# A position for every step of the first stage, pair of tiles by pair

## Chip, cores and metric

The program runs on all 8 cores of one Trainium2 chip, each core computing one of the 8 batch entries with the same instructions. The metric is device time in microseconds (us) of the slowest core. A core has TensorE (PE, with its weight loads as PEld), VectorE (DVE), ScalarE (ACT), GpSimd (POOL), and SyncE (SP), which here issues the loads. Each engine works through its own list of instructions in order; semaphores make one wait for another.

## Reference

One layer with three token mixers. What the stage in question computes is the top of it:

```python
h = rms_norm(x, g_norm)                     # x: 2048 tokens x 1024
proj = h @ w_in                             # w_in: 1024 x 7912, split into 14 parts
q_i = partial_rope(q_i, cos_a, sin_a)       # indexer queries, 8 heads x 64
k_i = partial_rope(k_i, cos_a, sin_a)       # indexer keys, 64
index = sum over heads of relu(q_i . k_i) * w_i     # w_i: 8 weights for a token
idx = top_k(index, 256)                     # for every query, causal
# then attention over the chosen keys, a latent attention, a cross-attention
# into 256 memory tokens, gates, merge and output projection
```

## The kernel before, in words

A core holds its 2048 tokens as 16 tiles of 128 rows; 2 further tiles are the memory tokens. The kernel is a row of stages with a barrier of all engines behind each. The change touches the first stage alone, which weaves six parts:

- **constants** (`const_stage`): four small loads, then on DVE 17 small operations that make the angles' turns, then two sines on ACT (`act_const`, line 198) into SIN and COS.
- **rows** (`rows_stage`): for tiles 0 to 17, SP loads the rows into a ring of six buffers (xin, line 351); ACT squares them and sums (377), and for every second tile takes Ln and Exp of the two sums (380, 382), which gives the scales rs; DVE scales the rows to bf16 (rb, 397); PE turns the tile by eight matmuls with the identity (364); ACT or DVE copies the result out of PSUM into hT or memT (387 on ACT, 402 on DVE). `evac_on_act` says which: every third tile goes to ACT, the others to DVE.
- **tables** (`tables_stage`): POOL makes CI and SI from SIN and COS (416 to 418).
- **first weights** (`first_weights_stage`): SP loads five pieces of w_in (283), one for the index keys (72 columns) and four of 128 columns for the index queries; POOL multiplies each by the norm's gain into bf16 (290).
- **index keys** (`index_keys_stage`), by pairs of tiles, eight pairs: PE projects (16 matmuls of 72 columns, line 312), DVE takes the weights w_i out (wall, 493) and rotates (494 to 499), ACT makes their absolute values (480), PE transposes (472), ACT copies to kiT (483).
- **index queries** (`index_queries_stage`), by the same pairs: PE projects (16 matmuls of 512 columns, line 312), DVE multiplies by the absolute weights, first the part to rotate (iqrf, 586), then the rest (iqhb, 589), POOL rotates (600 to 607), PE transposes in two halves (562), ACT copies each half to qiT (574).

In the order of an engine, what the parts give it is merged by `weave`. Each part is a generator that yields after each step how far it has come, from 0 to 1, and `part(stage, lo, hi)` stretches that over its own stretch of one common scale; the part with the smallest position goes next. So the order within an engine is fixed when the program is built, and an engine that waits for a semaphore holds up all that stands behind it in that order. A line that is worth seeing, as it is before:

```python
run(part(const_stage(), -0.3, 0.13), part(rows_stage(pk), 0.0, 0.85),
    part(tables_stage([(CI, SI, 0, 8, None)]), 0.14, 0.15),
    part(first_weights_stage(pk), 0.05, 0.25),
    part(index_keys_stage(...), 0.38, 1.13), part(index_queries_stage(...), 0.40, 1.15))
```

By these stretches PE turns tiles 0 to 6 before it projects the first keys and queries, and SP issues in the order: constants, tiles 0 and 1, keys' weights, tile 2, then a piece of the queries' weights and a tile by turns.

Behind the first stage's barrier comes the stage of index scores. Nothing of it starts earlier.

Of the kernel before, what the change touches and what calls it, by code (L numbers as in the profile page):

```python
# [14 lines left out]
D = 1024  # L15
# [17 lines left out]
def build_program():  # L33
# [24 lines left out]
    with ExitStack() as es:  # L58
# [26 lines left out]
        def weave(parts):  # L85
            left = [[lo, k, gen, lo, hi] for k, (gen, lo, hi) in enumerate(parts)]
# [57 lines left out]
        def const_stage():  # L144
# [48 lines left out]
            def act_const():  # L193
                act.wait_ge(ident_ready.s, 2)
                yield 0.95
# [79 lines left out]
        def first_weights_stage(st):  # L275
# [4 lines left out]
            def sp_first():  # L280
                for m, (name, s0, n) in enumerate(parts):
                    src, c0 = W[name][:2]
                    sp.dma_start(out=buf[m][:, :, 0:n], in_=src[0:1024, c0 + s0:c0 + s0 + n].rearrange("(kc p) n -> p kc n", p=128)).then_inc(first_ld[m].s, 16)
                    yield (m + 1) / 5

            def pool_first():
                for m, (name, s0, n) in enumerate(parts):
# [6 lines left out]
                    yield (m + 1) / 5  # L294
# [33 lines left out]
        def evac_on_act(u):  # L328
            return u % 3 == 0

        def wait_hT(e, i):

            k = sum(evac_on_act(x) for x in range(i + 1))
            e.wait_ge(rx_act.s, k)
            if i + 1 > k:
                e.wait_ge(rx_dve.s, i + 1 - k)

        def rows_stage(st):
# [7 lines left out]
            def sp_rows():  # L346
                for t in range(N):
                    if t >= NX:
                        sp.wait_ge(rx_bf.s, t - NX + 1)
                    src = x_d[t * 128:(t + 1) * 128, :] if t < NT else mem_d[(t - NT) * 128:(t - NT + 1) * 128, :]  # L350
                    sp.dma_start(out=xin[t % NX][:], in_=src).then_inc(rx_ld[t % NX].s, 16)  # L351
                    yield (t + 1) / (N + 3)

            def pe_rows():
                for t in range(N + 3):
                    u = t - 3
                    if u >= 0:
                        if u == 0:
                            pe.wait_ge(ident_ready.s, 2)
                        pe.wait_ge(rx_bf.s, u + 1)  # L360
                        if u >= 2:
                            wait_hT(pe, u - 2)
                        for b in range(8):
                            inst = pe.matmul(pairs[2 + u % 2][:, b // 4, (b % 4) * 128:(b % 4 + 1) * 128], lhsT=rb[u % 3][:, b * 128:(b + 1) * 128], rhs=identb[:, :], start=True, stop=True)
                        inst.then_inc(rx_tr.s, 1)
                    yield (t + 1) / (N + 3)
# [6 lines left out]
            def act_rows():  # L373
                for t in range(N + 3):
                    if t < N:
                        act.wait_ge(rx_ld[t % NX].s, 16 * (t // NX + 1))
                        n = ac_inc(act.activation(out=sq[t % 2][:], in_=xin[t % NX][:], func=AF.Square, accum_out=ss[:, t:t + 1]))
                        if t % 2 == 1:
                            act.wait_ge(ac.s, n)
                            n = ac_inc(act.activation(out=rs[:, t - 1:t + 1], in_=ss[:, t - 1:t + 1], func=AF.Ln, bias=epst[:], scale=1.0 / D))  # L380
# [1652 lines left out]
```

## Time and profile before

| | us |
|---|---|
| median of 3 runs (lowest to highest) | 1355.52 (1354.83 to 1356.85) |
| profiled execution, time | 1356.36 |
| profiled execution, span of the slowest core (core 5) | 1355.1 |
| spans of the eight cores | 1346.7 to 1355.1 |
| busy on core 5: PE, DVE, ACT, POOL | 1115.0, 920.4, 867.9, 364.7 |
| mean granted TensorE clock of the cores | 0.932 to 0.939 of full speed |
| end of the first stage on core 5 | about 97.8 |

Busy time is how long an engine had an instruction in work; matmuls are pipelined, so that busy groups of them overlap by some tenths of a microsecond. The granted clock is a share of full speed. All times of single instructions below are from core 5, counted from the start of its span.

### The profile page before, as it was taken

How to read it: one execution, taken by the hardware profiler on the slowest of the kernel's cores; microseconds unless marked ns; L12 is line 12 of the kernel's file. 1: busy time of each engine (PE TensorE's matmuls, PEld its weight loads, DVE VectorE, ACT ScalarE, POOL GpSimd, SP SyncE). 2: the span in 40 equal slices, each digit the busy share in tenths (PEclk: the TensorE clock that was granted, in tenths of full speed). 3: DMA queues.
4: the chain of work that ended last, by engine and by line, in shares of the span. 5: the costliest groups of instructions: out<-in, count | busy, mean ns of one | idle time of the engine just before them, and what ended most of it. 6: DMA issues, size and time to landing. Idle time of an engine off the chain costs nothing.

```text
span 1355.1 us, 23189 instructions; the slowest of 8 cores (1346.7 to 1355.1 us)
## 1 busy us (share of the span) xinstructions
PE 1115.0 (82%) x6637; PEld 502.0 (37%) x6637; DVE 920.4 (68%) x1349; ACT 867.9 (64%) x1396; POOL 364.7 (27%) x630
## 2 busy tenths in 40 slices
PE   1778888998947978889896666889978699999999
PEld 1432333443314432222362333333324244444434
DVE  5658888998986657777576674687564756676433
ACT  5537887998984668899764655989946822222200
POOL 3243342253343561000134364000000413243200
PEclk9999998999976988999997886999988999999999
DMA  8303220224343010000023311000001435445755
GB/s 251 108 14 92 70 64 1 83 75 130 117 128 94 1 37 15 1 1 1 21 48 101 87 63 63 1 1 1 1 0 32 109 98 151 132 133 152 221 172 201
DMA packets 138682, 104.09 MB, mean 77 GB/s; under 512 B 18112, under 2 KB 120640, under 8 KB 138304
## 3 DMA queue, kind: packets, MB, share of 16 engines
q1 hardware_dynamic: 129920, 86.87, 23.0%
q10 hardware_dynamic: 8640, 15.73, 3.4%
q8 instruction: 59, 0.97, 0.3%
q14 instruction: 63, 0.52, 0.1%
HBM read 82.63 MB, written 19.92 MB: 76 GB/s over the span
## 4 chain that ended last, share of the span: by engine, by line
PE 56%; ACT 13%; issue 12%; DVE 12%; DMA 3%; POOL 2%; SPq 1%; ACTq 1%; DVEq 0%; POOLq 0%
PE bank L312 34%; PE bank L993 6%; ACT sb_pT L928 4%; PE bank L1007 3%; PE bank L1016 2%; ACT sb_scr L1265 2%; PE bank L1181 2%; DVE sb_scr L1218 2%; DMA sb_stg<-w_in 2%; PE bank L1167 2%; PE bank L1018 1%; ACT sb_rec L931 1%; DMA sb_xin<-x 1%; SPq L351 1%; PE bank L1548 1%
## 5 line engine op out<-in xcount | busy, mean ns | idle before, releaser
L928 ACT ACTIVATE sb_pT<-bank 128x1024 bf16<-128x1024 f32 (+1 forms) x336 | 285.9, 911 | 31.8 <-PE bank L993 17.3
L312 PE MATMUL bank<-sb_wb,sb_hT 128*128 128x512 bf16 (+3 forms) x1024 | 195.6, 349 | 18.5 <-POOLq L79 9.4
L1319 DVE TENSOR_SCALAR_CACHE_REDUCE sb_scr<-sb_irow,sb_bmid 128x384 bf16<-128x384 f32 (+2 forms) x144 | 170.0, 1245 | 13.4 <-POOL sb_bmid L1282 11.4
L1265 ACT ACTIVATE sb_scr<-sb_irow,sb_bmid 128x2048 bf16<-128x2048 f32 (+4 forms) x80 | 133.6, 1670 | 9.5 <-POOL sb_bmid L1293 8.5
L263 POOL TENSOR_TENSOR sb_wg<-sb_stg,sb_gk 128x1024 bf16<-128x1024 f32 x24 | 48.4, 2030 | 322.9 <-DMA sb_stg<-w_in 234.1
L312 PEld LDWEIGHTS bank<-sb_wb,sb_hT 128*128 128x128 bf16 x1024 | 93.4, 101 | 105.4 <-issue 29.9
L312 PE MATMUL bank<-sb_hT,sb_wg 128*128 128x512 bf16 x544 | 130.2, 383 | 0.0
L939 DVE TENSOR_TENSOR sb_pT<-sb_pT,sb_maskT 128x1024 bf16<-128x1024 bf16 (+3 forms) x160 | 96.5, 623 | 46.2 <-ACT sb_pT L928 45.1
L1904 ACT ACTIVATE sb_sg<-bank 128x512 f32<-128x512 f32 x68 | 40.6, 597 | 133.1 <-PE bank L312 133.1
L312 PE MATMUL bank<-sb_yT,sb_wbn 128*128 128x512 bf16 x384 | 95.2, 382 | 6.5 <-DVEq L79 3.4
L993 PE MATMUL bank<-sb_qbT,sb_kbT 96*128 96x512 bf16 (+3 forms) x320 | 87.5, 355 | 14.2 <-ACT sb_pT L928 12.4
L263 POOL TENSOR_TENSOR sb_wb<-sb_stg,sb_gk 128x1024 bf16<-128x1024 f32 (+1 forms) x42 | 79.9, 1906 | 67.4 <-DMA sb_stg<-w_in 49.1
L1929 DVE SCALAR_TENSOR_TENSOR sb_tmpf<-sb_sg,bank 128x512 f32<-128x512 f32 x64 | 43.9, 686 | 73.0 <-PE bank L312 69.6
L1201 ACT ACTIVATE sb_scr<-bank 128x1024 bf16<-128x1024 f32 (+3 forms) x86 | 76.8, 917 | 22.3 <-PE bank L1167 21.4
L312 PE MATMUL bank<-sb_hT,sb_wb 128*128 128x512 bf16 x384 | 84.7, 379 | 5.1 <-ACT sb_kiT L820 4.8
L1007 PE MATMUL bank<-sb_pT,sb_vbu 128*128 128x512 bf16 (+3 forms) x320 | 86.5, 353 | 2.2 <-DVE sb_et L960 2.0
L1218 DVE TENSOR_SCALAR sb_scr<-bank 128x1024 bf16<-128x1024 f32 (+3 forms) x66 | 70.2, 1081 | 13.6 <-PE bank L1167 11.5
L312 PEld LDWEIGHTS bank<-sb_hT,sb_wg 128*128 128x128 bf16 x544 | 53.6, 99 | 65.5 <-issue 2.2
L993 PE MATMUL bank<-sb_qaT,sb_kaT 64*128 64x512 bf16 (+3 forms) x320 | 59.9, 367 | 20.5 <-ACT sb_pT L928 19.0
L1016 PE MATMUL bank<-sb_pT,sb_qiT 128*64 128x512 bf16 (+3 forms) x320 | 62.1, 383 | 2.9 <-DVE sb_pT L939 2.4
L1167 PE MATMUL bank<-sb_kiT,sb_qiT 64*64 64x512 bf16 (+3 forms) x608 | 53.4, 376 | 12.9 <-DVE sb_scr L1218 8.2
L951 DVE RECIPROCAL sb_rec<-bank 64x512 f32<-64x512 f32 x12 | 40.3, 3357 | 32.3 <-PE bank L1007 32.3
(248 smaller groups left out, 1985.9 us busy)
## 6 DMA issues: line engine op xcount, KB each, us to landing
sb_stg<-w_in SPq DMA_DIRECT2D x64, 512.0 KB, 4.3
sb_xin<-x SPq DMA_DIRECT2D x16, 512.0 KB, 8.9
out<-sb_oo ACTq DMA_DIRECT2D x32, 256.0 KB, 4.5
ga<-sb_maskT SPq DMA_DIRECT2D x28, 256.0 KB, 2.2
sb_hg<-ga ACTq DMA_DIRECT2D x28, 256.0 KB, 3.2
sb_stg<-w_br SPq DMA_DIRECT2D x24, 256.0 KB, 3.2
sb_stg<-w_mem SPq DMA_DIRECT2D x8, 512.0 KB, 3.7
sb_stg<-w_out SPq DMA_DIRECT2D x8, 512.0 KB, 4.5
```

The costliest lines, as they stand in the source:

```text
L263: pool.tensor_tensor(out=dst_ap, in0=stg[k][:, 0:kch, 0:n], in1=gain[:, 0:kch].unsqueeze(2).to_broadcast([128, kch, n]), op=ALU.mult).then ...
L312: inst = pe.matmul(ps_ap, lhsT=lhs_of(kc), rhs=rhs_of(kc), start=(kc == 0), stop=(kc == kch - 1))
L928: act.activation(out=pT[n % NP][:, :, lo:hi], in_=pairs[n % 2][:, :, lo:hi], func=AF.Exp, scale=float(scale)).then_inc(at_p.s, 1)
L939: dve.tensor_tensor(out=pT[n % NP][:, :, lo:hi], in0=pT[n % NP][:, :, lo:hi], in1=mask.unsqueeze(1).to_broadcast([128, 2, hi - lo]), op=AL ...
L993: inst = pe.matmul(ps[:, h, lo:hi], lhsT=kT_of(2 * b + h)[:, j * 128:(j + 1) * 128], rhs=qT_of(2 * b + h)[:, c * 512 + lo:c * 512 + hi], s ...
L1007: inst = pe.matmul(po[:, h, lo:hi], lhsT=vals[:, j, b, 64 * h:64 * h + 128], rhs=p_[:, h, lo:hi], start=start, stop=stop, skip_group_check ...
L1016: pe.matmul(po[h * 64:(h + 1) * 64, 0, lo:hi], lhsT=vals[:, j, 2 * b + h, :], rhs=p_[:, h, lo:hi], start=start, stop=stop, skip_group_chec ...
L1167: inst = pe.matmul(pairs[n % 3][o:o + 64, y, 0:w], lhsT=qiT[h * 64:(h + 1) * 64, hp, i * 128 + y * 64:i * 128 + (y + 1) * 64], rhs=kiT[h * ...
L1201: act.activation(out=rt[n % NR][:, :, 0:w], in_=pairs[n % 3][:, :, 0:w], func=AF.Relu).then_inc(ix_ra.s, 1)
L1218: dve.tensor_scalar(out=rt[n % NR][:, :, 0:w], in0=pairs[n % 3][:, :, 0:w], scalar1=0.0, scalar2=None, op0=ALU.max).then_inc(ix_rd.s, 1)
L1265: act.activation(out=ja[m % 2][:, 0:(i + 1) * 128], in_=row(i), func=AF.Sign, bias=mid[:, c:c + 1], scale=-1.0, accum_out=cnt[:, c:c + 1]) ...
L1319: dve.tensor_scalar(out=jv[r][:, 0:(i + 1) * 128], in0=row(i), scalar1=mid[:, c:c + 1], scalar2=0.0, op0=ALU.is_ge, op1=ALU.add, accum_out ...
```

## The change

The parts of the first stage yield the position of their next step instead of a share of their own length. The scale counts pairs of tiles: step t.0 projects the keys of pair t, t.3 its queries, and so on, and `part(..., None, None)` takes positions as they are. The rows' stage is split in two parts, `rows` (loads, squares, scaling, PE's transposes) and `turned` (the copies out of PSUM), and each of those gets positions of its own. The core of the diff:

```diff
 def weave(parts):
-    left = [[lo, k, gen, lo, hi] for k, (gen, lo, hi) in enumerate(parts)]
+    left = []
+    for k, (gen, lo, hi) in enumerate(parts):
+        if lo is None:
+            left.append([next(gen), k, gen, 0.0, 1.0])
+        else:
+            left.append([lo, k, gen, lo, hi])
...
 def act_const():
     act.wait_ge(ident_ready.s, 2)
-    yield 0.95
+    yield 1.053
...
 def sp_first():
+    yield -8.0
     for m, (name, s0, n) in enumerate(parts):
...
-        yield (m + 1) / 5
+        yield -8.0
 def pool_first():
+    yield -1.0
...
 def evac_on_act(u):
-    return u % 3 == 0
+    return u % 2 == 1
 def wait_hT(e, i):
     k = sum(evac_on_act(x) for x in range(i + 1))
...
+def wait_tile(e, i):          # waits for tile i's own engine alone
...
 def sp_rows():
+    yield -9.0
     for t in range(N):
+        if t == 2:
+            yield -7.0
...
+def turned(u, base):
+    if u == 2:
+        return base + 0.3
+    return u // 2 - 1 + base + 0.4 * (u % 2)
 def pe_rows():
+    for u in range(N):
+        yield turned(u, 0.2) if u > 1 else -1.1
...
+def act_squares():
+    for m in range(N // 2):
+        yield m - 1.85
...
+def act_turned():
+    for u in range(1, N, 2):
+        yield turned(u, 0.25) if u > 1 else -1.0
...
+def dve_scaled():
+    for v in range(N):
+        yield v // 2 - 1.5 + 0.4 * (v % 2)
...
+def dve_turned():
+    for u in range(0, N, 2):
+        yield turned(u, 0.3) if u > 0 else -1.05
...
 def pe_keys():
+    yield -0.5
     w = pe_weight("ki")
     for t in range(N):
-        wait_hT(pe, 2 * t + 1)
+        yield t + 0.0                    # projection; waits for each tile by itself
...
+        yield t + 0.4                    # transpose
 def act_keys():      # absolute weights at t + 0.12, copy to kiT at t + 0.45
 def dve_keys():      # waits for the tables at -0.05, then t + 0.1; signs at N + 0.0
...
 def pe_queries():
+    yield -0.4
     w = pe_weight("qi")
     for t in range(N + 1):
+        yield t + 0.3                    # projection of pair t
...
-        yield (t + 0.3) / (N + 1)
+        yield t + 0.65                   # transpose of pair t - 1, first half
...
-            yield (t + 0.75 + 0.25 * half) / (N + 1)
+            if half == 0:
+                yield t + 1.05           # second half
 def act_queries():   # copies to qiT at t + 0.7 and t + 1.1
 def dve_queries():   # at v + 0.6
...
-run(part(const_stage(), -0.3, 0.13), part(rows_stage(pk), 0.0, 0.85), part(tables_stage([(CI, SI, 0, 8, None)]), 0.14, 0.15),
-    part(first_weights_stage(pk), 0.05, 0.25), part(index_keys_stage(...), 0.38, 1.13), part(index_queries_stage(...), 0.40, 1.15))
+rows, turned = rows_stage(pk)
+run(part(const_stage(), -12.0, -1.6), part(rows, None, None), part(turned, None, None), part(tables_stage([(CI, SI, 0, 8, None)]), -0.9, -0.8),
+    part(first_weights_stage(pk), None, None), part(index_keys_stage(...), None, None),
+    part(index_queries_stage(...), None, None))
```

The instructions of the stage are the same ones before and after, except that tiles 1, 5, 7, 11, 13 and 17 are now copied out by ACT, which DVE copied, and tiles 0, 6 and 12 by DVE, which ACT copied; ACT copies 9 of the 18 tiles instead of 6.

## Rows read from the trace of the kernel before

**Rows 1.** Busy time by stretch: start:end and length, then each engine's busy time

```profile
0.00:36.34 36.34, 6.87 (x56) 5.48 (x57) 19.10 (x36) 19.60 (x35) 11.46 (x12) 1.00 0.85 247
36.34:97.80 61.46, 47.15 (x426) 28.51 (x424) 38.12 (x104) 27.55 (x62) 21.78 (x40) 0.96 0.18 53
```

**Rows 2.** Waits from 0 to 36.3: total us, times, longest

```profile
PE bank L364 <- DVE sb_rb L397: 25.8, 6, 15.0
```

**Rows 3.** Stretches from one projection of queries to the next, columns as in rows 1

```profile
43.35:55.19 11.84, 8.53 (x90) 6.25 (x91) 9.49 (x21) 6.17 (x17) 5.05 (x9) 0.89 0.49 144
...
82.38:88.23 5.85, 4.85 (x44) 2.67 (x42) 2.41 (x10) 1.75 (x5) 2.57 (x6) 1.00 0.01 3
```

**Rows 4.** Instructions in order of time, PE and DVE, one pair: start, us, what

```profile
62.53 3.62 PE L312 MATMUL bank<-sb_wb,sb_hT 128*128 128x512 bf16 x16
...
66.39 0.49 DVE L586 TENSOR_TENSOR sb_iqrf<-bank,sb_bst 128x128 f32<-128x128 f32 x2 [1.67 <-PE bank L312]
...
67.73 0.98 DVE L397 TENSOR_SCALAR sb_rb<-sb_xin,sb_rs 128x1024 bf16<-128x1024 f32 x1
...
69.07 0.61 PE L364 MATMUL bank<-sb_identb,sb_rb 128*128 128x128 bf16 x8 [0.68 <-DVE sb_rb L397]
69.54 3.61 PE L312 MATMUL bank<-sb_wb,sb_hT 128*128 128x512 bf16 x16
```

**Rows 5.** The same view: transposes of PE, and ACT's copy between two of them

```profile
72.99 0.27 PE L472 MATMUL bank<-sb_identb,sb_kxhb 128*128 128x128 bf16 x2
...
73.33 0.61 PE L364 MATMUL bank<-sb_identb,sb_rb 128*128 128x128 bf16 x8
...
80.63 0.59 ACT L574 ACTIVATE sb_qiT<-bank 128x512 bf16<-128x512 f32 x1
...
81.36 0.38 PE L562 MATMUL bank<-sb_identb,sb_iqhb 128*128 128x128 bf16 x4 [0.89 <-ACT sb_qiT L574]
```

**Rows 6.** The same view, ACT: a tile's copy, and a square with Ln and Exp

```profile
61.87 1.01 ACT L387 ACTIVATE sb_hT<-bank 128x1024 bf16<-128x1024 f32 x1
...
62.77 0.59 ACT L574 ACTIVATE sb_qiT<-bank 128x512 bf16<-128x512 f32 x1
...
67.11 1.06 ACT L377 ACTIVATE sb_sq<-sb_xin 128x1024 bf16<-128x1024 f32 x1
...
68.85 0.58 ACT L574 ACTIVATE sb_qiT<-bank 128x512 bf16<-128x512 f32 x1
```

**Rows 7.** The same view, the stage's beginning: tile 3, the queries' weights, tile 5

```profile
17.26 1.06 ACT L377 ACTIVATE sb_sq<-sb_xin 128x1024 bf16<-128x1024 f32 x1 [0.81 <-DMA sb_xin<-x]
...
18.48 1.28 ACT L380 ACT_TABLE_LOAD   x1
...
20.47 1.34 DVE L397 TENSOR_SCALAR sb_rb<-sb_xin,sb_rs 128x1024 bf16<-128x1024 f32 x1 [4.04 <-ACT sb_rs L382]
...
22.94 2.42 POOL L290 TENSOR_TENSOR sb_wb<-sb_first,sb_gk 128x1024 bf16<-128x1024 f32 x1
...
25.01 1.06 ACT L377 ACTIVATE sb_sq<-sb_xin 128x1024 bf16<-128x1024 f32 x1 [2.70 <-DMA sb_xin<-x]
```

**Rows 8.** Stretches of the stage: last columns are PE's clock, DMA's share, GB/s

```profile
12.00:15.00 3.00, 0.01 (x1) 0.05 (x2) 2.79 (x5) 1.96 (x4) 0.63 (x1) 1.00 1.03 276
```

**Rows 9.** Instructions in order of time: the first projections, and keys' small steps

```profile
36.34 5.34 PE L312 MATMUL bank<-sb_wb,sb_hT 128*128 128x72 bf16 x32
...
76.77 0.16 DVE L493 COPY sb_wall<-bank 128x16 f32<-128x16 f32 x1
...
77.02 0.22 ACT L480 ACTIVATE sb_bst<-sb_wall 128x16 f32<-128x16 f32 x1 [1.57 <-DVE sb_wall L493]
```

**Rows 10.** A stretch in which the granted clock fell, columns as in rows 8

```profile
52.00:56.00 4.00, 3.70 (x39) 3.25 (x40) 3.20 (x9) 2.98 (x7) 1.38 (x3) 0.57 0.70 243
```

**Rows 11.** The last pair's weighting on DVE, and DVE's first instruction behind the barrier

```profile
91.93 0.49 DVE L586 TENSOR_TENSOR sb_iqrf<-bank,sb_bst 128x128 f32<-128x128 f32 x2 [2.50 <-PE bank L312]
...
97.80 1.78 DVE L1380 COPY sb_maskT<-sb_tri 128x128 bf16<-128x128 bf16 x1 [3.05 <-ACTq L79]
```

More of the change, by code:

```diff
@@ L351, in sp_rows @@
                     sp.dma_start(out=xin[t % NX][:], in_=src).then_inc(rx_ld[t % NX].s, 16)
-                    yield (t + 1) / (N + 3)
+            def turned(u, base):
+                if u == 2:
+                    return base + 0.3
+                return u // 2 - 1 + base + 0.4 * (u % 2)
             def pe_rows():
[L355 to L366, printed above, removed]
+                for u in range(N):
+                    yield turned(u, 0.2) if u > 1 else -1.1
+                    if u == 0:
+                        pe.wait_ge(ident_ready.s, 2)
+                    pe.wait_ge(rx_bf.s, u + 1)
+                    if u >= 2:
+                        wait_tile(pe, u - 2)
+                    for b in range(8):
+                        inst = pe.matmul(pairs[2 + u % 2][:, b // 4, (b % 4) * 128:(b % 4 + 1) * 128], lhsT=rb[u % 3][:, b * 128:(b + 1) * 128], rhs=identb[:, :], start=True, stop=True)
+                    inst.then_inc(rx_tr.s, 1)
             def evac_views(u):
@@ L390, in dve_rows @@
-            def dve_rows():
-                for t in range(N + 3):
-                    v = t - 2
-                    if 0 <= v < N:
-                        dve.wait_ge(rx_rs.s, v // 2 + 1)
-                        if v >= 3:
-                            dve.wait_ge(rx_tr.s, v - 2)
-                        dve.tensor_scalar(out=rb[v % 3][:], in0=xin[v % NX][:], scalar1=rs[:, v:v + 1], scalar2=None, op0=ALU.mult).then_inc(rx_bf.s, 1)
-                    u = t - 3
-                    if u >= 0 and not evac_on_act(u):
-                        dve.wait_ge(rx_tr.s, u + 1)
-                        dst, src = evac_views(u)
-                        dve.tensor_copy(out=dst, in_=src).then_inc(rx_dve.s, 1)
-                    yield (t + 1) / (N + 3)
@@ L405, in rows_stage @@
-            return {"sp": sp_rows(), "pe": pe_rows(), "act": act_rows(), "dve": dve_rows()}, lambda: None
+                    act.wait_ge(ac.s, n)
+                    n = ac_inc(act.activation(out=rs[:, t - 1:t + 1], in_=ss[:, t - 1:t + 1], func=AF.Ln, bias=epst[:], scale=1.0 / D))
+                    act.wait_ge(ac.s, n)
+                    act.activation(out=rs[:, t - 1:t + 1], in_=rs[:, t - 1:t + 1], func=AF.Exp, scale=-0.5).then_inc(rx_rs.s, 1)
+            def act_turned():
+                for u in range(1, N, 2):
+                    yield turned(u, 0.25) if u > 1 else -1.0
+                    act.wait_ge(rx_tr.s, u + 1)
+                    dst, src = evac_views(u)
+                    act.activation(out=dst, in_=src, func=AF.Copy).then_inc(rx_act.s, 1)
```

60 lines of the change are left out of this document (31 added, 29 removed).

## Prediction

> **What bounds the kernel now.** The diff touches only the first stage, so I read the profile there. The stretches come first [rows 1]: up to 36.34 us PE is busy for 6.87 us, and from there to the stage's end at 97.80 for 47.15 of 61.46. So there is a beginning in which PE hardly works and a second part in which it is the fullest engine, but has holes. The waits of the beginning [rows 2] say that PE waits for scaled rows, 25.8 us in six waits: what it turns comes at the pace of the loads. But tiles 0 and 1 are turned before tile 2 is scaled at 20.47 [rows 7], and the first projection starts at 36.34 [rows 9], since the order puts seven tiles' transposes and all the queries' weights ahead of it.
>
> The stretches between projections [rows 3] then show the second part: 11.84 us for one pair at its start, 5.85 us for the last ones, for which no tile is left to turn. In between a pair takes 7.01 us: queries' projections start at 62.53 and 69.54 [rows 4]. The chain of waits inside those 7.01 us is in the same rows. Projection to DVE's weighting 3.86 us (62.53 to 66.39), weighting until DVE is free for the scaling of the next tile 1.34 (66.39 to 67.73), scaling to PE's transpose 1.34 (to 69.07), transpose to projection 0.47. That sums to 7.01, so it is the whole chain: the scaling of a tile stands on DVE behind the weighting, and PE's projection stands behind that tile's transpose. Neither PE nor DVE is full; their order makes the pace.
>
> **The change, part by part.** Its instructions are the same, so its price or gain is one of order. I take the new positions, sort them for each engine, and walk the result with the durations of the rows. What comes out for PE: tiles 0 and 1, the waits for both weights, then per pair t: keys t, second half of queries' transposes t-2, tile 2t+2, queries t, keys' transposes t, tile 2t+3, first half of transposes t-1. ACT per pair: second half's copy, absolute weights t, squares of tiles 2t+4 and 2t+5, keys' copy t, copy of tile 2t+3, first half's copy t-1. DVE per pair: keys t, copy of tile 2t+2, scaling of 2t+4, weighting t, scaling of 2t+5. In pair 0 the scaling of tile 4 thus stands ahead of the copy of tile 2 and of weighting 0.
>
> *SP's queue.* The five first weights now go ahead of tile 2. Tile 3 becomes the ninth of the large loads; before, the eighth (third piece of the queries' weights) was in use on POOL at 22.94 us and the tenth (tile 5) released ACT at 25.01 [rows 7]. The bytes ahead of it are the same kind, so tile 3 should land between the two: A = 23.5 us, where before it came at 17.26. The bound below is 22.9. The bound above: the five weights in one run have small rows; should they flow at two thirds of the 276 GB/s of the mixed stretch [rows 8], their 2.4 MB take 12.9 us instead of 8.6, and A is 27.8. The row nearest to it is the mixed one, so I stay at 23.5. SP issues no more loads than before and is held by nothing new, as tiles 2 to 5 need no freed buffer.
>
> *Sines.* They stand on ACT behind the first pair's Exp and ahead of the copy of tile 1, where ACT waits for tile 2 anyway. All of DVE's turns go ahead of its first scaling, which puts that scaling at about 15.2 us, 1 us later by my walk; the copy of tile 1 is then done at about 19, and ACT has over 2 us left until tile 2. So cost nothing; were that cover gone, they would cost two sines and a table load, 1.28 [rows 7] plus about 1. The number of table loads stays three; one still stands between tile 3's square and its Ln.
>
> A table switch in that place is where the Trainium skill would charge more. The row shows the load at 18.48 with 1.28 us and the scaling of tile 2 following at 20.47 [rows 7]. ScalarE: Activation LUTs, What ACT_TABLE_LOAD costs, puts a switch at 1283 ns of load plus about 1380 ns of drain, 2.66 us in all. By it the first scaling, and the result, would be up to 1.4 us later, 1346.5 instead of 1345.1; the trace agrees with the load and has no room there for the drain.
>
> *Weights and tables on POOL.* The last piece lands one place before tile 2, at about 20, and POOL needs 1.9 to 2.4 us [rows 7]: queries' weights ready at 22.5, tables at 24.4. The keys' step 0 on DVE comes behind the scaling of tile 3, at A + 4.6 = 28.1, so both are covered by about 4 us. Should the weights be late by more, all behind moves with them.
>
> *From tile 3 to queries 1.* From A: square, square's end, table load, Ln, Exp, scaling of tile 2 at A + 3.2 (17.26 to 20.47) [rows 7]; scaling of tile 3, then keys' step 0, 0.7 each; absolute weights 0.25 after it and 0.12 for the handover to the squares of tile 4 [the short row in rows 9 is of this size]; square of tile 4 1.05 and then from tile 5's square to the scaling 1.9, the same 3.2 without the 1.28 of table load. So tile 4 is scaled from A + 8.0. Then DVE: that scaling 0.75, copy of tile 2 1.15, weighting 0 of which the bank is free after 1.34 [rows 4] plus a handover 0.15: queries 1 can start at A + 11.4. PE has turned tile 2 and 3 and projected keys 1 by then, with pauses of 3 us, so I add what the first projections show: 5.34 us [rows 9] for the 32 matmuls which take 4.1 in a run, 1.2 more. Queries 1 at A + 12.6 = 36.1. Before it was 43.35.
>
> *A pair.* The weighting no longer stands between projection and transpose. The longest chain I find: tile 2t+1's transpose to ACT's copy 0.71 (0.61 and a handover 0.1), that copy until ACT takes the next 0.90 [rows 6], first half's copy until PE's second half 0.73 [rows 5], both halves' and keys' transposes on PE together 0.34 [rows 5], next tile's transpose to projection 0.47 [rows 4], projection to keys' transpose 3.45 (69.54 to 72.99) [rows 4, 5]. Sum 6.60. ACT's own load: 0.90 + 1.21 + 0.48 for the three copies, 0.1 for the absolute weights, 2.8 for the squares with Ln and Exp (1.05 + 1.74) [rows 6], 0.3 keys' copy: 5.8, under the sum. A ring through DVE: squares' scale to scaling, weighting, scaling, keys' step, absolute weights, squares: 0.2 + 0.75 + 1.34 + 0.9 + 0.25 + 0.1 + 2.8 = 6.3, near it. So the bound below is 6.60 and the one above the 7.01 of before; the scaling took 0.98 beside POOL [rows 4] against the 0.75 I use, which is where a tenth comes in, and I take 6.7. Six steps, from queries 1 to queries 7: 40.2. No pair is now without tiles to turn, so the cheap pairs of 5.85 [rows 3] are gone; that is in the sum.
>
> *The end.* From queries 7 to DVE's weighting 3.86, from there to the first instruction behind the barrier 5.87 (91.93 to 97.80) [rows 11]: 9.7.
>
> *The clock.* Before, PE's granted clock fell once inside the stage, 16 us after the projections began, to a mean 0.57 in 4 us, that is mostly to 1.2 GHz, half of the full 2.4 [rows 10]; 4 x 0.43 = 1.7 us is what it can cost, 1.3 where PE also waits. I count one such fall again, 1.3; none is the bound below, two the one above.
>
> Sum: 36.1 + 40.2 + 9.7 + 1.3 = 87.3 against 97.8, a gain of 10.5 us. Behind the barrier the same work follows, which I leave as it is. The profiled execution took 1356.36, so 1345.9; it is 0.8 above the median of 1355.52, against which I get 1345.1.
>
> **The rivals.** Within 0.2% (2.7 us) a measurement of this kernel can hardly tell a change from none.
>
> *Weights first starve the tiles.* With A at 27.8 all the rest shifts by 4.3, as tile 3 is at the head of the chain: gain 6.2, 1349.3. For it: PE waited 25.8 us for rows [rows 2], and the loads bind there. Against: the mixed rate. Chance 0.12.
>
> *ACT sets the pace.* It gets nine tile copies for six, with squares in front of keys' copy. If the squares come so late that the copy of the odd tile does by 0.6 in each pair, the pair takes 7.3 instead of 6.7: 3.6 us, 1348.7. For it: its 5.8 us leave 0.8, and absolute weights wait for DVE. Chance 0.15.
>
> *Given back by the clock.* A denser PE may see the clock fall more often here and in the stage of scores behind it. Five or six more falls of 1.7 eat 8.5 to 10 us: within 0.2%, about 1354.5. For it: 0.93 mean clock over the kernel. Against: the gain is in waits of the beginning, where PE stays mostly idle. Chance 0.08.
>
> *The change doesn't do what it says*, the new order resting on the same chain as before at 7.01 with queries 1 at 43 as before, and the cheap pairs gone: that would be 43.4 + 42.1 + 9.7 = 95.2, 2.6 less, 1352.9. Chance 0.04.
>
> *A ring of engines closes once per pair* (the slower side). Projection, weighting, scaling, keys' step, absolute weights, squares, keys' copy, tile's copy, first half's copy, second half's transpose, tile's transpose, projection: 3.86 + 1.34 + 0.9 + 0.25 + 0.1 + 2.8 + 0.3 + 0.9 + 0.73 + 0.23 + 0.47 = 11.9 us. In my walk it spans two pairs, 5.9 each, and hides. If a wait ties it to one pair it decides at once: the stage ends later than before from a pair of (97.8 - 36.1 - 9.7 - 1.3) / 6 = 8.45 us. Bound in half of the pairs (three of 11.9, three of 6.7) it gives 55.8 for 40.2, 15.6 more, 1360.7. For it: the 11.84 of one pair before [rows 3], which is of this kind. Against: each of its waits is for the pair before by the positions. Chance 0.06.
>
> **How the numbers follow.** Forecast 0.55, the five rivals 0.12, 0.15, 0.08, 0.04, 0.06. The forecast's own range: below A = 22.9, 6.60 a pair and no fall, 0.6 + 0.6 + 1.3 = 2.5 less, 1342.6, and 1.5 for falls of the clock elsewhere, 1341; above 7.01 a pair (1.9) and a second fall (1.3), 1348.3. To take in the two rivals that gain less, up to 1349.3, and each with a fall more, it goes to 1352. That leaves out the clock's and the ring's, and half of the fourth: 0.16. Faster by over 0.2%: 0.55 + 0.12 + 0.15 and a little of the fourth, 0.84. Slower 0.07, the ring and a little of the clock's; the same 0.09.
>
> **What would show it.** DVE's first scaling near 15.2 and tile 2's near 26.7. PE's first projection at about 22.5, under 1 us behind the queries' weights; queries 1 at about 36; six steps of about 6.7 up to queries 7 at about 77.6; the barrier near 87. ACT waits for loads until 23.5 and for PE before each odd tile's copy; PE waits for ACT ahead of the second half's transposes, no longer for DVE's scaling. PE waiting for the copy of an odd tile ahead of keys, or keys' transposes waiting over 1 us for the projection's end, would show ACT as the pace. What makes the prediction wrong is A over 26, a pair over 7.3, or a stage that ends at 87 while the total doesn't follow.

## The result, and the profile after

The changed kernel takes 1349.0 us in the median of five runs, the kernel before 1355.6 (1354.83 to 1356.85). Two of the five ran with one die disturbed and are left out of the ratio; the others took 1345.74, 1346.66 and 1349.0. The ratio is 0.9932, 95% interval 0.9918 to 0.9946, so the change is worth 9.2 us (7.3 to 11.1) of 1355.6. The forecast was 1345.1, that is 10.4 less than 1355.52, in a range of 1341 to 1352.

The profiled execution took 1346.66, its slowest core, 3, has a span of 1344.7. I read the stage on all eight cores and give means over them, since single cores differ by 2 us or more in when their loads land. The stage's end is where SP issues its first load behind the barrier.

| mean of 8 cores, us | before | after |
|---|---|---|
| tile 3's square on ACT ("A") | 17.4 | 27.1 (25.3 to 29.2) |
| first projection of PE | 36.0 | 25.6 |
| queries 1 on PE | 43.8 | 38.8 |
| end of the stage | 97.5 | 89.9 (87.7 to 91.9) |
| all behind it | 1253.3 | 1251.1 |
| span | 1350.8 | 1341.0 |

So the stage gives 7.6 of the 9.8 by which the mean span is shorter. The other 2.2 lie behind the barrier, where both kernels do the same work. The kernels below have 1248.6 to 1252.3 there, and single cores 1244 to 1258. The 1253.3 of the kernel before is from one execution and lies above all of these; in run 10 the mean span over six executions is 11.3 below that of nine executions of the kernel before, where the stage gives 8.0. So it stays open whether the 2.2 are scatter or an effect of the change.

Of the changed kernel, core 3: the stretches that answer to [rows 1, 3, 10], each engine's busy time, then the granted clock, DMA's share and GB/s.

```profile
0.00:26.26 26.26, 2.02 (x16) 1.58 (x17) 14.75 (x27) 7.22 (x11) 9.87 (x10) 1.00 0.83 198
26.26:90.42 64.16, 51.90 (x464) 30.51 (x464) 41.59 (x108) 43.09 (x89) 23.51 (x43) 0.97 0.36 110
39.08:47.24 8.16, 7.43 (x58) 4.02 (x59) 6.39 (x19) 4.98 (x11) 4.12 (x8) 0.82 0.49 148
73.71:80.31 6.60, 5.87 (x61) 3.68 (x59) 4.99 (x14) 5.18 (x12) 2.86 (x6) 1.00 0.00 0
15.00:21.00 6.00, 1.97 (x16) 1.55 (x16) 6.00 (x4) 0.94 (x2) 4.50 (x3) 1.00 0.86 203
...
39.00:42.00 3.00, 2.92 (x7) 1.02 (x8) 2.85 (x8) 1.99 (x4) 2.01 (x4) 0.50 0.50 134
```

The beginning is 10 us shorter than in [rows 1], and PE is busy for 2.02 us in it. The second part is a little longer than before (64.16 against 61.46) and holds more work. Its six steps from queries to queries are 8.16, 6.66 and four times 6.60; the dear 11.84 and the cheap 5.85 of [rows 3] are both gone. The last row but one is where the forecast missed: between 15 and 21 us the loads flow at 203 GB/s, on the eight cores at 198 to 224. Before, the same six microseconds had 285 to 306 on every core. What these rates are made of stands under the loads below.

The same core, instructions in order of time, from the loads to the second projection of queries ([rows 7, 9]).

```profile
15.21 4.69 DVE L416 TENSOR_SCALAR sb_rb<-sb_xin,sb_rs 128x1024 bf16<-128x1024 f32 x2
...
24.02 1.89 POOL L297 TENSOR_TENSOR sb_wb<-sb_first,sb_gk 128x1024 bf16<-128x1024 f32 x1 [1.48 <-DMA sb_first<-w_in]
...
26.26 6.84 PE L319 MATMUL bank<-sb_wb,sb_hT 128*128 128x72 bf16 x32 [5.20 <-POOLq L300]
26.40 1.06 ACT L397 ACTIVATE sb_sq<-sb_xin 128x1024 bf16<-128x1024 f32 x1 [4.22 <-DMA sb_xin<-x]
...
27.74 1.06 ACT L397 ACTIVATE sb_sq<-sb_xin 128x1024 bf16<-128x1024 f32 x1 [0.19 <-DMA sb_xin<-x]
...
28.97 1.28 ACT L399 ACT_TABLE_LOAD   x1
...
30.97 1.42 DVE L416 TENSOR_SCALAR sb_rb<-sb_xin,sb_rs 128x1024 bf16<-128x1024 f32 x2 [9.94 <-ACT sb_rs L401]
...
32.30 0.17 DVE L517 COPY sb_wall<-bank 128x16 f32<-128x16 f32 x1
...
32.68 1.04 ACT L397 ACTIVATE sb_sq<-sb_xin 128x1024 bf16<-128x1024 f32 x1
...
35.72 0.75 DVE L416 TENSOR_SCALAR sb_rb<-sb_xin,sb_rs 128x1024 bf16<-128x1024 f32 x1 [2.40 <-ACT sb_rs L401]
...
37.52 0.48 DVE L614 TENSOR_TENSOR sb_iqrf<-bank,sb_bst 128x128 f32<-128x128 f32 x2
...
39.08 5.09 PE L319 MATMUL bank<-sb_wb,sb_hT 128*128 128x512 bf16 x16
```

The steps come in the order that the forecast walked. Tiles 2 and 3 are waited for as DMA (26.40, 27.74); then table load, Ln, Exp, both scalings at 30.97, keys' step 0 at 32.30, tile 4's square at 32.68, its scaling at 35.72, weighting 0 at 37.52, queries 1 at 39.08. That is 11.3 us from tile 3 on this core, 11.7 in the mean.

A pair in the steady part, the same core ([rows 4 to 6]).

```profile
60.50 3.62 PE L319 MATMUL bank<-sb_wb,sb_hT 128*128 128x512 bf16 x16
...
63.95 0.28 PE L495 MATMUL bank<-sb_identb,sb_kxhb 128*128 128x128 bf16 x2
64.06 0.61 PE L384 MATMUL bank<-sb_identb,sb_rb 128*128 128x128 bf16 x8
...
64.77 1.02 ACT L408 ACTIVATE sb_hT<-bank 128x1024 bf16<-128x1024 f32 x1
...
65.69 0.59 ACT L601 ACTIVATE sb_qiT<-bank 128x512 bf16<-128x512 f32 x1
...
66.05 0.42 PE L319 MATMUL bank<-sb_wb,sb_hT 128*128 128x72 bf16 x8 [0.56 <-ACT sb_hT L408]
...
66.43 0.38 PE L588 MATMUL bank<-sb_identb,sb_iqhb 128*128 128x128 bf16 x4
66.66 0.61 PE L384 MATMUL bank<-sb_identb,sb_rb 128*128 128x128 bf16 x8
67.10 3.62 PE L319 MATMUL bank<-sb_wb,sb_hT 128*128 128x512 bf16 x16
```

Start to start: projection to keys' transpose 3.45, to the odd tile's transpose 0.11, to ACT's copy 0.71, to its next copy 0.92, to PE's second half 0.74, to the next tile's transpose 0.23, to the projection at 67.10 0.44. They sum to 6.60, which is the chain that the prediction named, with its length.

### The profile page after: what moved, and what is told of

The parts are those of the page before. It is cut to its first block, busy times and chain, and to the rows that moved or that the text cites. A ratio compares the mean times of both kernels' runs of the same rounds, so it can differ in the third digit from the quotient of the medians.

```text
span 1344.7 us, 23189 instructions; the slowest of 8 cores (1333.7 to 1344.7 us)
## 1 busy us (share of the span) xinstructions
PE 1107.7 (82%) x6637; PEld 498.1 (37%) x6637; DVE 928.4 (69%) x1346; ACT 872.3 (65%) x1399; POOL 365.1 (27%) x630
## 4 chain that ended last, share of the span: by engine, by line
PE 57%; ACT 14%; DVE 11%; issue 11%; DMA 2%; POOL 2%; SPq 1%; ACTq 1%; DVEq 0%; POOLq 0%
PE bank L319 35%; PE bank L1021 7%; ACT sb_pT L956 4%; PE bank L1035 3%; ACT sb_scr L1294 2%; PE bank L1044 2%; DVE sb_scr L1247 2%; PE bank L1210 2%; PE bank L1196 2%; PE bank L1046 1%; ACT sb_rec L959 1%; DMA sb_stg<-w_in 1%; PE bank L1577 1%; SPq L289 1%; DMA sb_xin<-x 1%
## 5 line engine op out<-in xcount | busy, mean ns | idle before, releaser
L1021 PE MATMUL bank<-sb_qbT,sb_kbT 96*128 96x512 bf16 (+3 forms) x320 | 87.4, 355 | 14.5 <-ACT sb_pT L956 12.6
L1230 ACT ACTIVATE sb_scr<-bank 128x1024 bf16<-128x1024 f32 (+3 forms) x86 | 76.9, 919 | 22.5 <-PE bank L1196 21.1
```

The lines of the kernel that those rows point to most:

```text
L1021: inst = pe.matmul(ps[:, h, lo:hi], lhsT=kT_of(2 * b + h)[:, j * 128:(j + 1) * 128], rhs=qT_of(2 * b + h)[:, c * 512 + lo:c * 512 + hi], s ...
L1230: act.activation(out=rt[n % NR][:, :, 0:w], in_=pairs[n % 3][:, :, 0:w], func=AF.Relu).then_inc(ix_ra.s, 1)
```

## The experiments

Ratios are against the kernel before, run in turns on the same chip; stage terms are means over eight cores of one profiled execution each. "Tile 3" is its square on ACT.

**1. Weights and tiles by turns again.** Tests whether the order of the loads alone carries the miss.

```diff
 def sp_first():
-    yield -8.0
+    yield -8.5
 ...
-        yield -8.0
+        yield -8.1 + 0.2 * m
 def sp_rows():
-        if t == 2:
-            yield -7.0
+        if t >= 2:
+            yield -8.2 + 0.2 * (t - 2) if t < 6 else -7.0
```

> Only SP's queue is put back: keys' weights, then tile 2, a piece of the queries' weights, tile 3, a piece, and so on; all other positions as in the changed kernel. Mean over the cores: changed kernel's tile 3 reaches ACT at 27.1 us, PE's first projection starts at 25.6, queries 1 at 38.8, the stage ends at 89.9. Theory 1 (two chains bound queries 1: tile 3 plus 11.7 us, and the queries' weights, since PE waits for them ahead of keys 0, plus 8.6 for a slow first projection of 6.8, weighting 1.4 and handovers): tile 3 comes at 17.4 as before, the last piece at about 29, first projection at about 30.8, queries 1 at 39.4, stage end 90.5, so 0.6 later, not earlier. Theory 2 (tile 3's landing alone is at the head of the chain, so weights first starve the stage): 9.6 us earlier, stage end about 80.5.

Ratio 0.9923 [0.9899, 0.9948]; the stage ends at 90.3, where the changed kernel has 89.9. Tile 3 is at 21.3 instead of 27.1, but the first projection only at 30.7 instead of 25.6, and queries 1 follow 9.7 behind it, at 40.4. So queries 1 are 1.6 later than in the changed kernel. That the end is only 0.4 later is owed to the first step behind them, 6.69 instead of 7.97, as PE's granted clock fell on no core here. Tile 3's square was expected at 17.4. The tile had landed at 17.0, but ACT had the copy of tile 1 ahead of it, which began only at 19.4, as DVE's work beside POOL took long (see the last section). Core 7 of this run, in order of time, then its stretch of the loads:

```profile
32.74 6.32 PE L319 MATMUL bank<-sb_wb,sb_hT 128*128 128x72 bf16 x32 [14.72 <-POOLq L300]
...
34.25 0.21 ACT L503 ACTIVATE sb_bst<-sb_wall 128x16 f32<-128x16 f32 x1 [11.08 <-DVE sb_wall L517]
34.38 1.04 ACT L397 ACTIVATE sb_sq<-sb_xin 128x1024 bf16<-128x1024 f32 x1
```

```profile
15.00:21.00 6.00, 1.86 (x16) 1.62 (x16) 2.90 (x4) 3.65 (x6) 3.77 (x2) 1.00 0.99 302
```

With tiles between the weights the loads flow at 280 to 302 GB/s again on all cores, so the 198 to 224 go with the order of the loads. PE now waits 14.72 us on this core for POOL's last piece, and the squares of tile 4 stand behind the first projection. So there are two chains to queries 1, 11.7 behind tile 3 and 9.7 behind the first projection, and each order of the loads shortens one and lengthens the other.

**2. Both halves of the queries' transposes in one place.**

```diff
 def pe_queries():
-            if half == 0:
-                yield t + 1.05
 def act_queries():
-        yield t + 0.7 + 0.4 * half
+        yield t + 0.7 + 0.01 * half
```

> Only the second half of the queries' transposes, and ACT's copy of it, go right behind the first half again. Changed kernel: 6.60 us from one projection of queries to the next, stage end 89.9 (mean of the cores). Theory 1 (the chain of 6.60 runs over the odd tile's copy, the first half's copy and the second half's transpose, with keys t hidden in the wait): PE now stands at the second half until 2.34 us behind the odd tile's transpose and keys' 0.5 us come after it: 7.1 a pair, six pairs, stage end 93.0. Theory 2 (ACT's own load paces a pair, wherever the transposes stand): 6.6 a pair, 89.9.

Ratio 0.996 [0.9945, 0.9975], stage end 92.8, a pair 7.27 (7.23 to 7.35) instead of 6.60. The waits of core 7 from 50 to 82 us (total, times, longest), which the changed kernel has no row for:

```profile
PE bank L588 <- ACT sb_qiT L599: 6.1, 4, 1.5
```

PE stands 1.5 us in each pair before the second half, because ACT has to copy the tile and then the first half. So the split into two places carries 0.67 of each pair, and counted from tile 3's square the stage is 3.7 us longer (66.6 against 62.9). The first expectation had the mechanism, and 7.1 for its size.

**3. Sines behind tile 2's square.**

```diff
 def act_const():
-    yield 1.053
+    yield 1.0745
 def act_squares():
+            if t == 3:
+                yield -0.8
```

> Only the two sines go back to their old place on ACT, behind the square of tile 2 and ahead of that of tile 3. Theory 1 (in the changed kernel they lie in ACT's wait for tile 2 and cost nothing; behind tile 2 they are on the chain from tile 3): table load 1.28 and two sines 0.95 fall behind tile 2's square, which ends at 26.9 (mean), so tile 3's square starts at about 29.2 instead of 27.1: stage end 2.1 later, 92.0. The tables on POOL come at about 31, still ahead of keys 0 on DVE. Theory 2 (ACT has slack there too, place is indifferent): 89.9.

Ratio 0.994 [0.9923, 0.9957]. The loads came earlier in this execution, so the stage has to be counted from tile 2: it ends 66.2 behind that square, in the changed kernel 64.5 behind it, in its second measurement (run 10) 64.2. ACT of core 4, in order of time:

```profile
23.68 1.06 ACT L399 ACTIVATE sb_sq<-sb_xin 128x1024 bf16<-128x1024 f32 x1 [1.01 <-DMA sb_xin<-x]
...
24.85 1.28 ACT L203 ACT_TABLE_LOAD   x1
26.14 0.52 ACT L203 ACTIVATE sb_SIN<-sb_rp_v 128x384 f32<-128x384 f32 x1
26.57 0.51 ACT L203 ACTIVATE sb_COS<-sb_rp_v 128x384 f32<-128x384 f32 x1
26.99 1.04 ACT L399 ACTIVATE sb_sq<-sb_xin 128x1024 bf16<-128x1024 f32 x1
```

The sines cost 1.7 to 2.0 us where nothing covers them; 2.1 was expected. Where the change put them they cost nothing as long as ACT is free before tile 2 lands. On the total alone the two could not be told apart.

**4. The table of Ln loaded in the gap.** A column of epst is run through Ln into a scrap tile behind the sines.

```diff
 def act_const():
+    act.activation(out=scrap[:], in_=epst[:], func=AF.Ln)
```

> Adds one Ln of a single column behind the sines, whose result is not used, so that ACT's third table load falls into its wait for tile 2 and not between tile 3's square and its Ln. Theory 1 (the chain from tile 3 holds the 1.28 us of the load): queries 1 and the stage end 1.3 earlier, 88.6. Theory 2 (a switch costs 2.66 us with a drain, as the Trainium skill, ScalarE: Activation LUTs, What ACT_TABLE_LOAD costs, has it): 2.7 earlier, 87.2. Theory 3 (queries' weights already bind, at 8.6 us behind the first projection): no more than 4 us are to be had, so either shows in full; none earlier would mean that the first projection or weighting 0 binds.

Ratio 0.992 [0.989, 0.995]. From tile 3's to tile 4's square it is 3.64 instead of 4.93, 1.29 less, and the stage ends 61.55 behind tile 3 instead of 62.87, 1.32 less. ACT of core 0:

```profile
20.94 1.28 ACT L205 ACT_TABLE_LOAD   x1
22.23 0.20 ACT L205 ACTIVATE sb_scrap<-sb_epst 128x1 f32<-128x1 f32 x1
...
26.48 1.05 ACT L399 ACTIVATE sb_sq<-sb_xin 128x1024 bf16<-128x1024 f32 x1
27.43 0.19 ACT L399 ACTIVATION_READ_ACCUMULATOR sb_sq<-sb_xin 128x1 f32 x1
27.71 0.29 ACT L401 ACTIVATE sb_rs<-sb_ss,sb_epst 128x2 f32<-128x2 f32 x1
```

A table load on the chain costs its own 1.28 us and nothing more. The Trainium skill (ScalarE: Activation LUTs, What ACT_TABLE_LOAD costs) would have it 2.66 with a drain of about 1.38; the loads here are followed by their function 1.29 us after their start (20.94, 22.23), and the measurement decides.

**5. Tiles 2 and 3 ahead of the weights.**

```diff
 def sp_rows():
-        if t == 2:
+        if t == 4:
```

> Tiles 2 and 3 are loaded ahead of the five first weights; all other positions as in the changed kernel (means over the cores: tile 3 on ACT at 27.1, first projection 25.6, queries 1 at 38.8, stage end 89.9, that is queries 1 plus 51.1). Theory 1 (queries 1 is the later of two chains): tile 3 lands by 15, but the queries' weights come two tiles later, first projection at about 28.5, queries 1 8.7 us behind it at 37.2, stage end 88.3. Theory 2 (only tile 3's landing counts): 10 us or more earlier, stage end under 80.

Ratio 0.9896 [0.9869, 0.9924]. Tile 3 is at 19.9, the first projection at 27.3, queries 1 at 37.0, again 9.7 behind the projection; end 86.9. The weights in one run flow slowly here too, at 219 to 250 GB/s on the eight cores. Core 0, the slowest, where the DMA engines are busy nearly all the time and still move less:

```profile
15.00:21.00 6.00, 2.02 (x16) 1.55 (x16) 3.19 (x3) 3.14 (x5) 4.27 (x3) 1.00 0.97 219
```

So 7.2 us off tile 3 bring queries 1 only 1.8 forward, because the weights' chain takes over. The end gains 3.0, the other 1.2 in the first step, in which PE's clock did not fall on any core: 6.69 us instead of 7.97.

**6. Keys' step 0 ahead of tile 2's scaling.**

```diff
 def dve_keys():
-    yield -0.05
+    yield -0.6
-        yield t + 0.1
+        yield t + 0.1 if t > 0 else -0.55
```

> DVE takes keys 0 (with its wait for the tables) ahead of the scaling of tiles 2 and 3 instead of behind it. Theory 1 (the chain from tile 3 goes square, Ln, Exp, two scalings, keys 0, absolute weights, squares of tile 4): from tile 3's square to tile 4's it takes 4.93 us in the changed kernel; without scalings and keys in it 3.1; queries 1 and the stage end come 1.8 earlier, at tile 3 plus 9.9 and plus 61.1. Theory 2 (squares of tile 4 wait for its load, or the weights' chain binds): no change or less than 1 us. Of the loads' own scatter the comparison is freed by counting from tile 3's square.

Ratio 0.989 [0.986, 0.992]. Tile 3 to tile 4 is 3.11, queries 1 come 9.6 behind tile 3 and the end 60.4 behind it instead of 62.9. Core 5, in order of time:

```profile
25.87 1.06 ACT L397 ACTIVATE sb_sq<-sb_xin 128x1024 bf16<-128x1024 f32 x1 [0.47 <-DMA sb_xin<-x]
...
27.09 1.28 ACT L399 ACT_TABLE_LOAD   x1
28.39 0.30 ACT L399 ACTIVATE sb_rs<-sb_ss,sb_epst 128x2 f32<-128x2 f32 x1
...
28.89 0.20 ACT L503 ACTIVATE sb_bst<-sb_wall 128x16 f32<-128x16 f32 x1
28.99 1.04 ACT L397 ACTIVATE sb_sq<-sb_xin 128x1024 bf16<-128x1024 f32 x1
```

The absolute weights no longer wait for DVE's two scalings, so tile 4's square follows Exp at once. The end of the stage gains 2.5 us: 2.1 by queries 1, and 0.4 in the first step, in which the clock did not fall on three of the cores. That the 2.1, for which 1.8 was expected, arrive in the end shows that tile 3's chain is the one that sets it in the changed kernel.

**7. First half of the transposes sooner.**

```diff
 def pe_queries():
-        yield t + 0.65
+        yield t + 0.55
-                yield t + 1.05
+                yield t + 0.98
 def act_queries():
-        yield t + 0.7 + 0.4 * half
+        yield t + 0.62 + 0.48 * half
```

> PE takes the first half of the queries' transposes ahead of the odd tile's transpose, and the second half ahead of the next keys' projection; ACT copies the first half ahead of the odd tile. Theory 1 (the pair's 6.60 us run over odd tile's copy, then first half's copy, then second half's transpose): the first half's copy now runs beside the odd tile's transpose, and what is left is odd tile's copy, second keys' projection, next tile, projection, 6.45 a pair, stage end 0.9 earlier from queries 1. Theory 2 (the ring over DVE and the squares, which I summed to 6.3, is in truth 6.6): 6.60 stays.

Ratio 0.9911 [0.9888, 0.9934]; a pair stays at 6.60, the end is 62.2 behind tile 3 instead of 62.9. The chain only changes its members. On core 3 it is now, start to start, projection to the first half's transpose 3.57, to that half's copy 0.54, to the odd tile's copy 0.48, to that tile's keys 1.28, to the next tile's transpose 0.25, to the projection 0.45, in sum 6.57. The 0.15 a pair that the first expectation took off did not come; the gain of 0.7 in the end lies outside the steady pairs, 0.3 in the first step and 0.4 behind queries 7.

**8. 4, 6 and 7 together**, the edits as above.

> The table load in the gap, keys 0 ahead of the scalings and the first half sooner, together. If they add: 1.3 + 1.8 + 0.9 = 4.0 us from the stage, which then ends at 85.9 (mean), 1342 against 1346 of the changed kernel. If the weights' chain takes over (8.7 us behind the first projection at 25.6, so queries 1 at 34.3 at best), nothing is lost yet, as tile 3 plus 8.6 is 35.7. If the first two don't add, queries 1 stays at tile 3 plus 9.9 or more.

Ratio 0.9886 [0.9864, 0.9908], median 1341.58. Queries 1 come 8.8 behind tile 3, the stage ends 59.3 behind it, at 85.5: 3.6 of the 4.0 expected, 3.0 by queries 1 and 0.6 in the first step, in which the clock did not fall on five of the cores. Here the two chains nearly meet, as the first projection at 24.8 is 10.2 ahead of queries 1. It has the lowest ratio of all that ran, but those of 5, 6 and 11 overlap with it. Its interval lies below that of the changed kernel, 0.9918 to 0.9946; with that kernel's second measurement, run 10, it just overlaps.

**9. Order of 5, and a busy PE ahead of the projections.** Forty matmuls of the identity into a bank that the projections then overwrite.

```diff
 def pe_keys():
+    for _ in range(40):
+        pe.matmul(pairs[0][:, 0, 0:128], lhsT=identb[:, :], rhs=identb[:, :], start=True, stop=True)
```

> As the kernel with tiles 2 and 3 ahead of the weights (first projection 27.3, its 32 matmuls 6.3 us, queries 1 at 37.0, stage end 86.9, means over the cores), and PE runs 40 matmuls on the identity, whose result is not used, while it waits for the weights. Theory 1 (queries 1 hangs on the weights' chain, and the first projections are slow because PE was idle before: 0.43 us for a 512-column matmul, 0.22 later): the 32 matmuls take about 4.2, queries 1 comes at 34.9, stage end 84.8, or 86.2 if the granted clock then falls in the next projections as in the changed kernel. Theory 2 (the slow matmuls come from something else, such as the loads running beside them): 6.3 and 86.9 as they are.

Ratio 0.9914 [0.9887, 0.9941], end 86.5 against 86.9 of run 5. The burst ran right behind tile 1's transpose, and PE was idle again for 2.8 to 8 us before the projections, which took 5.4 to 6.8 us. The granted clock fell to a mean of 0.61 to 0.86 between 24 and 36 us on all cores. As PE was idle again before the projections, the run tells nothing for or against either theory.

**10. The changed kernel again.**

> The changed kernel itself once more, as a control: stage end 89 to 90 (mean over the cores), tile 3 on ACT at 25.5 to 27 as the loads scatter, stage end at tile 3 plus 62.9, 6.60 a pair from queries 2 on, a ratio to the kernel before near 0.993. Theory 1 says that it must stay behind the versions with a shorter chain run beside it; a ratio as low as theirs would make their gain in time unclear, whatever the stage shows.

Ratio 0.9918 [0.9897, 0.994], tile 3 at 26.7, end 89.5, 62.8 behind it, a pair 6.60, first step long on all cores again.

**11. Run 8 and the forty matmuls.**

> The three edits together (stage end 85.5, queries 1 at 35.0, which is first projection plus 10.1 and tile 3 plus 8.8) and the 40 matmuls on the identity while PE waits for weights. Theory 1 (both chains nearly meet in that kernel): the weights' chain gets 2 us shorter, but tile 3 plus 8.6 holds, so queries 1 gains 0.2 to 0.8 and the stage ends at about 85.0. Theory 2 (the weights' chain alone held it): 2 us, 83.5. A clock fall in the next projections would cost 1.4 in either.

Ratio 0.9897 [0.9871, 0.9922], end 85.5, as run 8. PE of core 3, one of seven cores where the burst leads straight into the projections:

```profile
22.75 4.33 PE L485 MATMUL bank<-sb_identb 128*128 128x128 bf16 x40
...
26.91 4.14 PE L321 MATMUL bank<-sb_wb,sb_hT 128*128 128x72 bf16 x32
```

On all seven the 32 matmuls take 4.14 us, where run 8 had 5.4 to 7.0. But the burst ran on after the weights were ready: the first projection starts at 27.0 in the mean instead of 24.8, and its matmuls end at 31.4, in run 8 at 31.1. So the weights' chain was not made shorter. Queries 1 come 8.9 behind tile 3 and the stage ends where it did, which fits the chain from tile 3 but cannot decide between the two theories.

## Why the prediction held, and where it missed

By its own steps, means of the eight cores:

| term | forecast | measured | off by |
|---|---|---|---|
| A, tile 3's square | 23.5 | 27.1 | +3.6 |
| A to queries 1 | 12.6 | 11.7 | -0.9 |
| six steps and one fall of the clock | 40.2 + 1.3 | 41.0 | -0.5 |
| queries 7 to the end | 9.7 | 10.1 | +0.4 |
| end of the stage | 87.3 | 89.9 | +2.6 |
| work behind the barrier | 0 | -2.2 | -2.2 |

**Loads: the step that failed.** "The bytes ahead of it are the same kind, so tile 3 should land between the two: A = 23.5 us." The prediction also said that A over 26 would make it wrong, and A was 27.1: by its own sign this step failed, although the total is inside its range. In seven other runs with this order of loads (2, 4, 6, 7, 8, 10 and 11; run 3 has the sines ahead of tile 3) A was 25.4 to 26.7, so the term is short by 1.9 to 3.6. The load that had the same bytes ahead of it before is the third piece of the queries' weights, which landed at 23.5 in the mean. The prediction counts it as the eighth load and tile 3 as the ninth, but by one count both are the ninth. So the 23.5 is, by way of a slip, just when those bytes were there before.

What was mis-sized is the time that these bytes take. Some 4.8 MB, tile 3 included, had moved by 21.3 us before and by 24.1 in the changed kernel, by 23.0 to 23.9 in the other runs with its order (3 among them), by 21.3 in run 1 and 22.4 in run 5. The row taken as the nearest, 276 GB/s [rows 8], is of weights and tiles by turns. The weights are moved in packets of 512 bytes, which took 33.0 ns each before, 33.6 in run 1 and 33.6 in run 5, where the stretch from 15 to 21 us holds nothing else and flows at 234 GB/s in the mean. A tile's packets of 4096 bytes took 172 ns before. So a byte of the weights costs much the same by turns and in one run, and the mixed stretch is the faster one because 47% of its bytes are tiles. That explains one part: a piece of weights now stands in the place of a tile, about 0.7 us by these packets (an estimate: 1024 of 33 ns against 128 of 172, over 16 engines). In the changed kernel the small packets took 36.8 ns and the engines were busy for 0.92 of the stretch instead of 0.99, so it moved 212 GB/s, 0.72 of the 293 before; other runs with its order have 228 to 241 in the mean. And the sixteen parts of tile 3 landed 3.9 us apart, from 23.1 to 27.0, where those of the third piece before were 2.8 apart. Why the engines drift apart in this order is not shown.

The rival *weights first starve the tiles*, which was given 0.12, is what happened in its direction. Its price, two thirds of the rate and A = 27.8, is 0.7 above the changed kernel's A and more above the others'; its stage gain was 6.2, where 7.6 was measured and 8.0 in run 10. That the total came nearer to the forecast than this term is luck: 0.9 came back in the next term, 0.5 in the steps, and 2.2 lie behind the barrier and are not explained. Run 1 shows that the order of the loads is the cause: by turns, 4.8 MB are there as early as before.

**Weights: late by 3, covered as said.** The first projection was forecast at 22.5 and came at 25.6. The weights' chain ends 9.7 behind the first projection, at 35.3, and queries 1 stood at 38.8: a cover of 3.5, where the prediction had about 4. Runs 1 and 5 show what happens when it is gone.

**Tile 3 to queries 1.** The terms held one by one (on core 3: tile 2 scaled at A + 3.2, keys' step 0 at A + 4.6, tile 4 scaled at A + 8.0). The 1.2 for slow matmuls was not due, as keys 1 and the transposes took 0.68 each on core 3; the slow ones were the first 32, beside the chain.

**The pair.** The chain of 6.60 is there with its members, and its sum is the pace; the tenth for DVE's company with POOL was not needed. Run 2 shows that it is the transposes' two places that carry it.

**ACT's pace.** One sign that the prediction named for this rival did appear: PE waits 0.56 for the copy of the odd tile ahead of its keys. The wait that it forecast instead, for ACT ahead of the second half's transposes, did not. The pair is 6.60 all the same, since the first half's copy, next on ACT, ends later still. So the sign could not tell the two apart; the pace could. Run 2, at 7.27, shows what a pair costs when PE does wait for both copies in a row.

**The clock.** It fell once amid the stage, as counted, though earlier: on core 3 from 39 to 42 us at a mean of 0.50, the level of 1.2 GHz, where the projection took 5.09 instead of 3.62 us. That was in the first step after PE's slow start, on all eight cores, and again in run 10. Before, it had so fallen on four of the eight cores (2, 3, 5 and 6), between 51 and 60 us; the forecast took its one fall from core 5. In both kernels it falls on every core once more, to the same level, in the last 4 us ahead of the barrier, and stays there into the next stage. The mean clock over the kernel is 0.934 to 0.946, before 0.932 to 0.939, so nothing was given back.

**The sines.** Free in their place, 1.7 to 2.0 us elsewhere (run 3). But the walk to them was off. DVE's first scaling was forecast for 15.2 and came at 14.4 to 20.4 on the eight cores, 17.3 in the mean, since DVE's turns and scalings ran beside POOL's scaling of the weights. The copy of tile 1 on ACT, forecast to be done at 19, was done at 22.9. Tile 2 landed at 25.4 and its square began 0.1 later, so the lateness of the loads kept this cover. In run 10 it was gone on some cores, and tile 2's square began 0.8 behind its landing in the mean. Core 6 of that run, where the tile had landed at 23.0:

```profile
24.90 1.02 ACT L408 ACTIVATE sb_hT<-bank 128x1024 bf16<-128x1024 f32 x1 [5.24 <-PE bank L384]
25.82 1.05 ACT L397 ACTIVATE sb_sq<-sb_xin 128x1024 bf16<-128x1024 f32 x1
```

The rule of a dearer table switch, 1.4 us by the prediction's working, did not come (run 4).

**The ring.** It spans two pairs, as walked. No step is above 6.66 but the one with the clock's fall.

**The end** is 0.4 longer. On core 3:

```profile
80.31 3.62 PE L319 MATMUL bank<-sb_wb,sb_hT 128*128 128x512 bf16 x16
...
85.11 1.02 ACT L408 ACTIVATE sb_memT<-bank 128x1024 bf16<-128x1024 f32 x1 [0.58 <-PE bank L384]
...
86.76 0.38 PE L588 MATMUL bank<-sb_identb,sb_iqhb 128*128 128x128 bf16 x4 [1.53 <-ACT sb_qiT L601]
...
89.69 0.60 ACT L601 ACTIVATE sb_qiT<-bank 128x512 bf16<-128x512 f32 x1 [0.62 <-PE bank L588]
90.42 1.78 DVE L1409 COPY sb_maskT<-sb_tri 128x128 bf16<-128x128 bf16 x1 [3.42 <-ACTq L79]
```

The last tile's copy now stands on ACT ahead of the two last pairs' halves, which then go one after the other with PE. Before, DVE copied that tile, and the weighting to the barrier took 5.87 [rows 11]; here it is 6.24 (84.18 to 90.42).

## What to carry to other kernels

The GB/s of a stretch depend on which rows it carries. When loads of small and of large rows are put in another order, price what stands ahead of a load by the packets of each kind, and not by the rate of a mixed stretch, and leave room for the parts of one load to land microseconds apart. Where two chains meet at one instruction, work out both to their end and take the time between them as the most that any edit of one can give. Work that is put into an engine's wait for a load is free only as long as nothing ahead of it slows down. Count a stage from the event that scatters, here tile 3's landing, before comparing runs that differ by one or two microseconds, and take out a fall of the clock that one run had and the other had not: here it hid 1.3 us.

## What the runs showed of the hardware

- *DMA.* Pieces of w_in with rows of 128 floats in one run: 198 to 224 GB/s between 15 and 21 us on the cores of the changed kernel, with the engines busy for 0.86 to 0.95 of the time, and 203 to 269 in the other runs with its order; mixed with tiles of 1024 floats a row 280 to 306. A packet of 512 bytes took 33 to 37 ns in the mean, one of 4096 bytes 172 ns in the mixed stretch. Whether it is the rows' length or where they begin in memory was not tried.
- *DVE beside POOL.* Two scalings of 128x1024, 0.75 us each when alone, took 4.69 us on core 3 (15.21) while POOL scaled weights. Core 0 of run 4 shows it in single instructions:

```profile
17.92 1.97 POOL L299 TENSOR_TENSOR sb_wb<-sb_first,sb_gk 128x1024 bf16<-128x1024 f32 x1 [0.67 <-DMA sb_first<-w_in]
18.24 2.06 DVE L197 TENSOR_TENSOR sb_rp_v<-sb_rp_v,sb_rp_m 128x384 f32<-128x384 f32 x1
```

  DVE's turn takes 0.56 us alone. Here it ends at 20.30, 0.41 behind the end of POOL's instruction at 19.89, so that it must have done most of its work only then. The Trainium skill (SBUF — State Buffer, SBUF: two separate sides) calls the port pair of the two an exclusive lock, held for the whole instruction; the trace agrees to within 0.2 us. In the changed kernel's profiled execution it cost next to nothing, being covered by the wait for tile 2; in run 10 it did not stay covered.
- *PE after idleness.* The first 32 matmuls took 5.5 to 6.9 us. Those of 512 columns begin at 0.43 us each, half of the pace of 3.62 for sixteen, and reach 0.22 within the group, while the granted clock shows 1.00. With PE busy right up to them they took 4.14 (run 11, seven cores). The fall to 0.50 at about 39 us followed such a start in the changed kernel on all cores, and after a like start in runs 1 and 5 on none. What decides it stays open.
